# Bidirectional DeltaNet on Trainium2: the inverse's plain form turned by VectorE in blocks of 32, and the table's zeros written in another block

## The chip, the core and the metric

One core of a Trainium2 chip runs the whole program. The metric is device time in microseconds (us); the time before is the median of three runs. All numbers are float32.

## What is computed

The kernel is one layer of a hybrid diffusion backbone on 128 context tokens and 512 latent tokens of width 1024: a token mixer (a bidirectional gated DeltaNet with 8 heads of 128, beside a bidirectional Mamba-2 SSD with 32 heads), merged by gates, then a hierarchical mixture of experts. The change touches the inverse in the DeltaNet and, in the merge, a write of zeros. For each head, direction and chunk of 64 tokens the reference solves a unit triangular system:

```python
lmat = jnp.where(strict, jnp.einsum("bhnik,bhnjk->bhnij", kb, k) * decay, 0.0)
tinv = lax.linalg.triangular_solve(eye + lmat, jnp.broadcast_to(eye, lmat.shape), left_side=True,
                                   lower=True, unit_diagonal=True)
u = tinv @ (v * beta[..., None])
w = tinv @ (kb * jnp.exp(gc)[..., None])
...
v_new = u_c - jnp.einsum("bhck,bhkv->bhcv", w_c, S)
o = jnp.einsum("bhck,bhkv->bhcv", qg_c, S) + jnp.einsum("bhij,bhjv->bhiv", attn_c, v_new)
S = S * glast_c[..., None, None] + jnp.einsum("bhck,bhcv->bhkv", kdec_c, v_new)
```

The kernel works with chunks of 128 instead. The experts' results go to a table `yd` in DRAM, from which each token later gathers its two rows; places that no expert writes must hold zeros.

## The kernel before

The program is a sequence of blocks: condition, statistics, ssd, deltanet, merge, route, experts, combine. Within a block each engine has its own hand-written order of work, and engines wait for each other by semaphores (`wait_ge`). An engine works strictly through its own list.

**DeltaNet block** (`deltanet`, from L572). There are 10 units: 5 tiles of 128 tokens in two directions, forward (units 0 to 3 and 8) and backward. They go in three groups, `GROUPS = [(0, 4), (4, 4), (8, 2)]`: two of four units (128x512 elements) and one of two (128x256). A head is `inverse` and then `chain`, the scan over the tiles. While head h is inverted, the projections, convolutions and turns of head h+1 are fitted in between; on TensorE the function `between` holds them, on VectorE and ScalarE they stand in `inverse`.

The inverse doubles the size of solved diagonal blocks in six levels. It starts from blocks of 2, made on VectorE (`first_blocks`, `add_one`); level l joins two of size 2^(l+1). `D_` holds the plain form and `DT` the turned form. A level needs both:

- TensorE: `blocks_X` (L774, in the last level L776) multiplies the matrix by `D_` into PSUM, a 64x64 product for each half of a unit. VectorE's `mask_X` (L1296, for group 2 L1301 as well; last level L1292) masks it into X. TensorE's `blocks_DT` (L789, last level L791) multiplies X and `DT` and adds into a PSUM tile that L868 has filled with the first `DT`. ScalarE's `keep_DT` (L1046) copies that to `DT`.
- The plain form: `turn_D` (L806) turns the first `DT` on TensorE, and ScalarE's `keep_D` (L1039) copies it to `D_`. In each level but the last, `blocks_D` (L799) forms the same product turned, and `add_D` (L1282, VectorE) adds it to `D_` for groups 0 and 1. For group 2 ScalarE's `keep_D` copies it.

A level on TensorE is, for g = 0, 1, 2: `blocks_DT`, `blocks_D`, a piece of other work (`fill(l, g)`); then `blocks_X` of the next level for group 0, `fill(l, 3)`, groups 1 and 2, `fill(l, 4)`. The fills are the projections of the next head (L692 latent columns, two of eight k-slices a piece; L695 context columns), `turn_o` in level 0, `turn_v` in level 1, `turn_k` in level 3 (all three L712), and `sums` (L726).

On VectorE the order of `inverse` is:

```python
convolve(h, V)
for l in range(LEVELS):
    mask_X(h, l)            # add_D(h, l, 0) stands before its group 2
    if l < LEVELS - 1:
        add_D(h, l, 1)
    ...                     # level 0: silu, normed, begin, gated; 1: convolve; 2: silu, mask_att; 3: convolve; 4: silu, keep_kn
```

`convolve` is L1221 and L1223, `silu` L1232 and L1233, `mask_att` L1306 to L1309, `normed` L1314, `gated` L1319 and L1320, `keep_kn` L1251. `turn_o` on TensorE waits for `normed`, and `gated` for `turn_o`.

SP loads the four slices of w_in of later heads (L650) in `load`, up to one head and a half ahead.

**Merge block** (`merge`, from L1976). For 8 column blocks TensorE multiplies hT, oT and yT by weights (L2074 latent, L2078 context), and in blocks 1 to 4 also two slabs of w_ada each (L2054). SP's queue holds the weights (L2006), the slabs (L2009) and, after the loads of its second turn, the zeros: 64 partitions of a small zero tile written repeatedly to all of `yd` (L2029, 16 MB). ScalarE waits for that write at its end.

Of the kernel before, what the change touches and what calls it, by code (L numbers as in the profile page):

```python
# [11 lines left out]
ALU = mybir.AluOpType  # L12
AX = mybir.AxisListType

P = 128
# [3 lines left out]
D = 1024  # L19
# [25 lines left out]
LEVELS = 6  # L45
# [104 lines left out]
def build(nc, x_prompt, x_sample, state_gdn, state_ssd, c, c_ctx, w_ada, b_ada, w_in, gdn_conv_w, gdn_conv_b,  # L150
# [32 lines left out]
    with top:  # L183
# [10 lines left out]
        with mix_stack:  # L194
# [5 lines left out]
            with bulk:  # L200
# [19 lines left out]
                stage(deltanet, bank, cst, C, hT, ST, cwT, vecT, half, shared, oT, levels, w_in, w_gdn_out, state_gdn, new_gdn, kept)  # L220
                wo = kept[:, :].rearrange("p (k n) -> p k n", k=KD)
                wo_in = [sem(f"wo_in{n}") for n in range(2)]
                stage(merge, bank, yd, hT, oT, yT, mT, shared, cT, ada, w_ada, b_ada, w_in, w_gdn_out, w_ssd_out, kept, wo, wo_in, w_o)
# [348 lines left out]
def deltanet(nc, sb, sem, bank, cst, C, hT, ST, cwT, vecT, half, shared, oT, levels, w_in, w_gdn_out, state_gdn, new_gdn, kept):  # L572

    own = ExitStack()
    with own:
# [11 lines left out]
        cw = S("cw", [P, TAPS, 3])  # L587
        cb = S("cb", [P, 3])
# [37 lines left out]
        HALF = P // 2  # L626
# [12 lines left out]
                 "g_bm", "g_seg", "g_dec", "g_KQ", "g_att", "g_attm", "g_D2", "g_Dturn", "g_Dkept", "g_Dadd", "g_X", "g_Xkept", "g_DT", "g_DTkept",  # L639
                 "g_KS", "g_QS", "g_R", "g_qs", "g_vnew", "g_vn", "g_vd", "g_O", "g_SU", "g_state", "g_osum", "g_qsadd", "g_oss", "g_osc",  # L640
                 "g_on", "g_oturn", "g_head", "g_dve", "g_pool", "g_zg", "g_pad")
# [4 lines left out]
        with nc.Block() as block:  # L646
# [38 lines left out]
            def _(pe):  # L685
# [75 lines left out]
                def blocks_X(h, l, g):  # L761

                    u0, m = GROUPS[g]
                    if l == 0:
                        pe.wait_ge(s["g_Dkept"], 8 * h + g + 1)
                    elif g < 2:
                        pe.wait_ge(s["g_Dadd"], 10 * h + 2 * l + g - 1)
                    else:
                        pe.wait_ge(s["g_Dkept"], 8 * h + l + 3)
# [23 lines left out]

                def blocks_D(h, l, g):

                    u0, m = GROUPS[g]
                    for u in range(m):
                        for c in (same(u0 + u), other(u0 + u)):
                            last = pe.matmul(tiles4(xdv(g))[c, u, c], DT[c, u0 + u, c], X[c, u0 + u, c], start=True, stop=True, skip_group_check=True)  # L799
                    last.then_inc(s["g_Dturn"], 1)  # L800

                def turn_D(h, g):

                    u0, m = GROUPS[g]
                    for u in range(m):
                        last = pe.transpose(xdv(g)[:, u * P:(u + 1) * P], DT[:, u0 + u, :], C(C_ID))  # L806
                    last.then_inc(s["g_Dturn"], 1)
# [46 lines left out]
                def inverse(h, par, first=False, more=True):  # L854
# [17 lines left out]
                    for l in range(LEVELS):  # L872
                        inner = l < LEVELS - 1
                        for g in range(3):
                            blocks_DT(h, l, g)
                            if inner:
                                blocks_D(h, l, g)
# [2018 lines left out]
```

## Time and profile before

| | us |
|---|---|
| median of 3 runs | 2194.84 (2194.12 to 2198.97) |
| span of the profiled execution | 2190.1 |
| around the span, to the median | 4.7 |
| TensorE busy in it | 2001.6 (91%) |
| VectorE | 1030.6 (47%) |
| ScalarE | 493.6 (23%) |
| GpSimd | 279.8 (13%) |

A busy TensorE is not TensorE at its peak, since the ends of matmuls are modelled. In the profile PE is TensorE's matmul, PEld its weight load (which overlaps it), DVE VectorE, ACT ScalarE, POOL GpSimd, SPq SP's queue. The DeltaNet block's inverses lie between 664 and 1303 us of the span, the merge block from 1333 us on. One float32 matmul gives two records or more.

### The profile page before, as it was taken

What the parts mean: (1) busy time and instruction counts of PE and PEld (TensorE: products, weight loads), DVE (VectorE), ACT (ScalarE), POOL (GpSimd) and SP (SyncE); (2) the same over time, 40 slices, a digit from 0 to 9 for tenths busy, and PEclk for the clock granted to TensorE, in tenths of its full rate; (3) what the DMA queues carried; (4) which work ended last, traced back from release to release, by engine and by line L of the source; (5) the groups of instructions that cost most, each with busy time, mean ns of one, the idle gap of its engine ahead of it and who ended that gap; (6) DMA issues with size and microseconds to landing.
All of it is one profiled execution on the core that took longest, in us unless ns stands there. A gap on an engine that the chain in (4) does not pass through costs nothing. (4 is left out here: it accounts for less than half of the span.)

```text
span 2190.1 us, 33298 instructions
## 1 busy us (share of the span) xinstructions
PE 2001.6 (91%) x13714; PEld 1170.0 (53%) x13714; DVE 1030.6 (47%) x1998; ACT 493.6 (23%) x1211; POOL 279.8 (13%) x333
## 2 busy tenths in 40 slices
PE   4999999999989999999999979996899994899985
PEld 2554545545456666666666665553455544444432
DVE  4656566565656666666676561000000266222224
ACT  1323314233222333333333331000000000111111
POOL 0030020200210210211101100000000010321202
PEclk8999999999989999999999999998999995899998
DMA  9121201211010110110101014498530444899983
GB/s 320 55 68 48 58 10 49 68 49 39 11 33 12 44 30 16 45 31 16 42 10 39 2 47 145 148 249 207 197 86 12 166 194 192 289 357 420 419 343 149
DMA packets 173670, 258.23 MB, mean 118 GB/s; under 512 B 14695, under 2 KB 142504, under 8 KB 159184
## 3 DMA queue, kind: packets, MB, share of 16 engines
q1 hardware_dynamic: 163608, 235.43, 32.2%
q0 software_dynamic: 8096, 15.75, 2.0%
q10 hardware_dynamic: 1816, 4.93, 0.6%
q8 instruction: 109, 1.79, 0.3%
q14 instruction: 41, 0.34, 0.0%
HBM read 229.55 MB, written 39.10 MB: 123 GB/s over the span
## 5 line engine op out<-in xcount | busy, mean ns | idle before, releaser
L692 PE MATMUL bank<-hT,shared 128*128 128x512 f32 x368 | 179.0, 614 | 0.0
L1532 PE MATMUL bank<-hT,shared 128*128 128x512 f32 x352 | 159.7, 608 | 9.3 <-DVE xT L1908 9.3
L1586 PE MATMUL bank<-kept,hT 128*128 128x512 f32 x320 | 149.6, 604 | 0.0
L2101 DVE SCALAR_TENSOR_TENSOR prod<-gth,bank 128x512 f32<-128x512 f32 x16 | 11.0, 688 | 267.2 <-PE bank L2074 267.2
L1532 PEld LDWEIGHTS bank<-hT,shared 128*128 128x128 f32 x352 | 66.9, 195 | 86.5 <-issue 86.3
L2074 PE MATMUL bank<-yT,wm 128*128 128x512 f32 x256 | 111.2, 592 | 0.0
L1046 ACT COPY DT<-bank 128x512 f32<-128x512 f32 (+1 forms) x120 | 61.8, 515 | 200.5 <-PE bank L799 199.5
L2074 PE MATMUL bank<-hT,wm 128*128 128x512 f32 x224 | 97.9, 595 | 3.1 <-DVE prod L2103 3.1
L1282 DVE TENSOR_TENSOR D_<-D_,bank 128x512 f32<-128x512 f32 x80 | 55.0, 687 | 93.9 <-PE bank L799 93.9
L692 PEld LDWEIGHTS bank<-hT,shared 128*128 128x128 f32 x368 | 63.6, 190 | 54.8 <-issue 50.0
L1586 PEld LDWEIGHTS bank<-kept,hT 128*128 128x128 f32 x320 | 57.5, 189 | 62.6 <-issue 60.4
L1223 DVE SCALAR_TENSOR_TENSOR conv<-padded,cw,conv 128x644 f32<-128x644 f32 x96 | 86.3, 899 | 3.4
L1855 DVE SCALAR_TENSOR_TENSOR kept<-spadded,scw,kept 128x644 f32<-128x644 f32 x96 | 85.4, 890 | 3.4
L789 PEld LDWEIGHTS bank<-DT,kept 64*64 64x64 f32 x1600 | 56.6, 135 | 53.7 <-DVE kept L1301 24.4
L2074 PEld LDWEIGHTS bank<-yT,wm 128*128 128x128 f32 x256 | 48.6, 190 | 61.2 <-issue 61.2
L789 PE MATMUL bank<-DT,kept 64*64 64x64 f32 x1600 | 72.1, 225 | 9.9 <-DVE kept L1296 6.5
L2520 PE MATMUL bank<-ring,xgT 128*128 128x512 f32 (+1 forms) x192 | 78.6, 600 | 2.4 <-DMA ring<-in_w_exp_up_dram 2.4
L2668 DVE SCALAR_TENSOR_TENSOR eh<-eth,bank 128x256 f32<-128x256 f32 x22 | 9.3, 421 | 142.9 <-ACT eth L2643 142.9
L1803 POOL TENSOR_TENSOR kept<-xt,dter 128x512 f32<-128x512 f32 x32 | 39.9, 1266 | 280.8 <-ACT xt L1713 227.8
L1296 DVE TENSOR_TENSOR kept<-bank,negm 128x512 f32<-128x512 f32 (+1 forms) x120 | 68.7, 595 | 14.3 <-PE bank L774 13.3
L2254 PE MATMUL bank<-kept,shared 128*128 128x512 f32 x160 | 71.1, 605 | 2.1 <-PEq L1998 2.1
L2074 PEld LDWEIGHTS bank<-hT,wm 128*128 128x128 f32 x224 | 42.0, 190 | 57.1 <-issue 57.1
(438 smaller groups left out, 3702.6 us busy)
## 6 DMA issues: line engine op xcount, KB each, us to landing
shared<-in_w_in_dram SPq DMA_DIRECT2D x58, 512.0 KB, 5.5
kept<-in_w_ada_dram SPq DMA_DIRECT2D x8, 2048.0 KB, 12.8
yd<-mzero SPq DMA_DIRECT2D x1, 16128.0 KB, 97.5
ring<-in_w_exp_gate_dram SPq DMA_DIRECT2D x12, 1024.0 KB, 13.6
ring<-in_w_exp_up_dram SPq DMA_DIRECT2D x12, 1024.0 KB, 17.7
ring<-in_w_exp_down_dram SPq DMA_DIRECT2D x12, 1024.0 KB, 19.1
kept<-in_w_exp_down_dram SPq DMA_DIRECT2D x10, 1024.0 KB, 16.8
aw<-in_w_ada_dram SPq DMA_DIRECT2D x8, 1024.0 KB, 23.6
```

Source lines behind the costliest of these rows:

```text
L692: last = pe.matmul(bank[LATB[j]][:, :], wof(j)[:, k, :], hT[:, k, SEQ:T], start=(k == 0), stop=(k == KD - 1), skip_group_check=True)
L789: last = pe.matmul(tiles4(dtv(g))[c, u, c], X[c, u0 + u, c], DT[c, u0 + u, c], start=(g == 2), stop=(g == 2 or l == LEVELS - 2), skip_grou ...
L1046: act.copy(DT[:, u0:u0 + m, :], tiles4(dtv(g))).then_inc(s["g_DTkept"], 1)
L1223: ins = STT(out=to, in0=x[:, k:k + CW], scalar=cw[:, k, j:j + 1], in1=to, op0=ALU.mult, op1=ALU.add)
L1282: TT(out=D_[:, u0:u0 + m, :], in0=D_[:, u0:u0 + m, :], in1=tiles4(xdv(g)), op=ALU.add).then_inc(s["g_Dadd"], 1)
L1296: ins = TT(out=X[:, u0:u0 + m, :], in0=tiles4(xdv(g)), in1=mask, op=ALU.mult)
L1532: pe.matmul(bank[a][:, :], wn(n)[:, k, :], hT[:, k, SEQ:T], start=(k == 0), stop=(k == KD - 1))
L1586: last = pe.matmul(bank[Z][:, :], hT[:, k, t * P:(t + 1) * P], wz[:, k, :], start=(k == 0), stop=(k == KD - 1), skip_group_check=True)
L1855: ins = STT(out=c3, in0=padded[:, n % 3, k:k + CW], scalar=cw[:, k, n:n + 1], in1=c3, op0=ALU.mult, op1=ALU.add)
L2074: last = pe.matmul(bank[j][:, :], W(at + k), src[:, k, SEQ:T], start=(k == 0), stop=(k == kk - 1))
L2254: last = pe.matmul(bank[2 * (t % 2) + h][:, :], mT[:, k, t * P:(t + 1) * P], wo[:, k, h * 512:(h + 1) * 512], start=(k == 0), stop=(k == K ...
L2520: last = pe.matmul(bank[2 + slot][at, :], xgT[:, slot, k, at], wgu[w][:, k, :, :], start=(k == 0), stop=(k == KD - 1))
```

## The change

In the DeltaNet inverse, `turn_D`, `blocks_D` and ScalarE's `keep_D` go, and `add_D` too. VectorE's own transpose, which turns every 32x32 block in place, writes `D_` instead: `turn_first` turns the first `DT` (three instructions ahead of the convolution of v), and a new `turn_D` turns the new `DT` in each level but the last. Groups 0 and 1 are read from PSUM behind `blocks_DT`; group 2 is read from `DT` behind ScalarE's copy. Up to level 3 the solved blocks are no larger than 32, so whole tiles are turned; in level 4 the blocks are 64, and just the one 32x32 quarter that is new is turned, from one range of 32 partitions to another (groups 0 and 1 one instruction each, group 2 two). ScalarE's `keep_DT` of groups 0 and 1 waits for the turn; the one of group 2 waits for TensorE alone.

The zero tile and the write of `yd` move from the merge block to the DeltaNet block. The tile is cleared on GpSimd at the block's start, and the write is issued by ScalarE after the chain of head 0, no longer by SP; ScalarE waits for it at the block's end.

```diff
@@ -761,12 +762,7 @@
                     u0, m = GROUPS[g]
-                    if l == 0:
-                        pe.wait_ge(s["g_Dkept"], 8 * h + g + 1)
-                    elif g < 2:
-                        pe.wait_ge(s["g_Dadd"], 10 * h + 2 * l + g - 1)
-                    else:
-                        pe.wait_ge(s["g_Dkept"], 8 * h + l + 3)
+                    pe.wait_ge(s["g_Dturn"], 18 * h + 3 * l + g + 1)
                     for u in range(m):
@@ -790,21 +786,6 @@
                             last = pe.matmul(tiles4(dtv(g))[a, u, b], X[b, u0 + u, a], DT[b, u0 + u, b], start=True, stop=True, skip_group_check=True)
                     last.then_inc(s["g_DT"], 1)
-
-                def blocks_D(h, l, g):
-
-                    u0, m = GROUPS[g]
-                    for u in range(m):
-                        for c in (same(u0 + u), other(u0 + u)):
-                            last = pe.matmul(tiles4(xdv(g))[c, u, c], DT[c, u0 + u, c], X[c, u0 + u, c], start=True, stop=True, skip_group_check=True)
-                    last.then_inc(s["g_Dturn"], 1)
-
-                def turn_D(h, g):
-
-                    u0, m = GROUPS[g]
-                    for u in range(m):
-                        last = pe.transpose(xdv(g)[:, u * P:(u + 1) * P], DT[:, u0 + u, :], C(C_ID))
-                    last.then_inc(s["g_Dturn"], 1)
@@ -866,15 +847,12 @@
                         pe.wait_ge(s["g_D2"], 3 * h + g + 1)
                         pe.matmul(dtv(g), C(C_ID), flat(DT[:, u0:u0 + m, :]), start=True, stop=False, skip_group_check=True)
-                        turn_D(h, g)
                     for g in range(3):
                         blocks_X(h, 0, g)
                     for l in range(LEVELS):
                         inner = l < LEVELS - 1
                         for g in range(3):
                             blocks_DT(h, l, g)
-                            if inner:
-                                blocks_D(h, l, g)
                             fill(l, g)
@@ -1033,16 +1011,12 @@
                         act.copy(att[:, par, BW, t0:t0 + m, :], xdv(b).rearrange("p (t a n) -> p t a n", a=2, n=P)[:, :, 1, :]).then_inc(s["g_att"], 1)
-                def keep_D(h, turn, g):
-                    u0, m = GROUPS[g]
-                    act.wait_ge(s["g_Dturn"], 18 * h + turn + 1)
-                    act.copy(D_[:, u0:u0 + m, :], tiles4(xdv(g))).then_inc(s["g_Dkept"], 1)
-
                 def keep_DT(h, l, g):
                     u0, m = GROUPS[g]
                     act.wait_ge(s["g_DT"], 18 * h + 3 * l + g + 1)
                     if l < LEVELS - 1:
-                        act.wait_ge(s["g_Dturn"], 18 * h + 3 * l + g + 4)
+                        if g < 2:
+                            act.wait_ge(s["g_Dturn"], 18 * h + 3 * l + g + 4)
                         act.copy(DT[:, u0:u0 + m, :], tiles4(dtv(g))).then_inc(s["g_DTkept"], 1)
@@ -1058,8 +1032,6 @@
                 def inverse(h, par, first=False, more=True):
                     n = h + 1
-                    for g in range(3):
-                        keep_D(h, g, g)
                     if not first:
@@ -1090,7 +1062,6 @@
                             if more and l == 4:
                                 raw(n, V)
-                            keep_D(h, 3 * l + 5, 2)
@@ -1132,12 +1103,16 @@
                 inverse(0, 0, first=True)
                 chain(0, 0)
+                act.wait_ge(s["g_blank"], 1)
+                act.dma_start(yd.rearrange("(p b) (c n) -> p (b c) n", p=SLOT, c=4),
+                              zero[0:SLOT, :].unsqueeze(1).broadcast_to([SLOT, NPLACE // SLOT * 4, D // 4])).then_inc(s["g_blankout"], 16)
                 for h in range(1, GH - 1):
                     inverse(h, h % 2)
                     chain(h, h % 2)
                 inverse(GH - 1, 1, more=False)
                 chain(GH - 1, 1, more=False)
                 squares_o(GH - 1)
+                act.wait_ge(s["g_blankout"], 16)
@@ -1186,6 +1161,7 @@
                 pool.memset(padded[:, :, :], 0.0).then_inc(s["g_pad"], 1)
+                pool.memset(zero[:, :], 0.0).then_inc(s["g_blank"], 1)
                 masks(0, 0)
@@ -1276,15 +1252,33 @@
                         TT(out=DT[:, u0:u0 + m, :], in0=D_[:, u0:u0 + m, :], in1=cst[:, C_ID:C_ID + 1, :].broadcast_to([P, m, P]), op=ALU.add).then_inc(s["g_D2"], 1)
-                def add_D(h, l, g):
+                def turn_first(h):
+                    for g, (u0, m) in enumerate(GROUPS):
+                        dve.wait_ge(s["g_D2"], 3 * h + g + 1)
+                        dve.transpose(flat(D_[:, u0:u0 + m, :]), flat(DT[:, u0:u0 + m, :])).then_inc(s["g_Dturn"], 1)
+
+                def turn_D(h, l, g):
                     u0, m = GROUPS[g]
-                    dve.wait_ge(s["g_Dturn"], 18 * h + 3 * l + g + 4)
-                    TT(out=D_[:, u0:u0 + m, :], in0=D_[:, u0:u0 + m, :], in1=tiles4(xdv(g)), op=ALU.add).then_inc(s["g_Dadd"], 1)
+                    if g < 2:
+                        src = tiles4(dtv(g))
+                        dve.wait_ge(s["g_DT"], 18 * h + 3 * l + g + 1)
+                    else:
+                        src = DT[:, u0:u0 + m, :]
+                        dve.wait_ge(s["g_DTkept"], 18 * h + 3 * l + g + 1)
+                    if l < LEVELS - 2:
+                        last = dve.transpose(flat(D_[:, u0:u0 + m, :]), flat(src))
+                    else:
+                        for u1, k in kinds(g):
+                            a = same(u1).start
+                            lo, hi = slice(a, a + QUAR), slice(a + QUAR, a + HALF)
+                            to, at = (hi, lo) if lowers(u1) else (lo, hi)
+                            last = dve.transpose(D_[to, u1:u1 + k, at], src[at, u1 - u0:u1 - u0 + k, to])
+                    last.then_inc(s["g_Dturn"], 1)
                 def mask_X(h, l):
                     for g, (u0, m) in enumerate(GROUPS):
                         if g == 2 and l < LEVELS - 1:
-                            add_D(h, l, 0)
+                            turn_D(h, l, 0)
                         dve.wait_ge(s["g_X"], 18 * h + 3 * l + g + 1)
@@ -1321,11 +1315,13 @@
                 def inverse(h, par, first=False, more=True):
                     n = h + 1
+                    turn_first(h)
                     convolve(h, V)
                     for l in range(LEVELS):
                         mask_X(h, l)
                         if l < LEVELS - 1:
-                            add_D(h, l, 1)
+                            turn_D(h, l, 1)
+                            turn_D(h, l, 2)
                         if l == 0:
@@ -1988,8 +1984,6 @@
         gth = S("gth", [P, 2, T])
         prod = S("prod", [P, 2, T])
-        zero = S("mzero", [P, D // 4])
-        zero_ready, yz_out = sem("m_zero"), sem("m_yz")
         SRC = ((0, KD, hT), (KD, KD, hT), (2 * KD, KD, oT), (3 * KD, KS, yT))
@@ -2024,10 +2018,6 @@
                             sp.wait_ge(aw_used, k + 1)
                             slab(k + 2)
-                    if n == 1:
-                        sp.wait_ge(zero_ready, 1)
-                        sp.dma_start(yd.rearrange("(p b) (c n) -> p (b c) n", p=SLOT, c=4),
-                                     zero[0:SLOT, :].unsqueeze(1).broadcast_to([SLOT, NPLACE // SLOT * 4, D // 4])).then_inc(yz_out, 16)
                     if n == SLABS - 1:
@@ -2043,7 +2033,6 @@
             def _(pool):
                 pool.memset(brow[:, :, :], 0.0).then_inc(b_blank, 1)
-                pool.memset(zero[:, :], 0.0).then_inc(zero_ready, 1)
@@ -2088,7 +2077,6 @@
                     act.wait_ge(m_done, 5 * n + 5)
                     act.activation(gth[:, :, 0:SEQ], bank[4][:, 0:2 * P].rearrange("p (j n) -> p j n", j=2), ACT.Tanh, scale=0.5).then_inc(m_tanh, 1)
-                act.wait_ge(yz_out, 16)
```

The argument lists of both functions and the lists of semaphores follow.

## Rows read from the trace of the kernel before

**Rows 1.** Busy time of each engine, third head of the DeltaNet block.

```profile
core 0: us, PE busy (x) PEld busy (x) DVE busy (x) ACT busy (x) POOL busy (x), PEclk, DMA share, GB/s
...
836.00:922.00 86.00, 83.39 (x952) 58.42 (x951) 56.06 (x127) 30.41 (x86) 13.04 (x21) 1.00 0.12 30
```

**Rows 2.** Order of time, SP and PE, merge: start, us, engine, line, xcount, idle before.

```profile
1426.86 0.65 SPq L2029 DMA_DIRECT2D yd<-mzero  x1
1464.83 56.14 SPq L2006 DMA_DIRECT2D wm<-in_w_in_dram  x2
...
1539.49 3.53 PE L2054 MATMUL bank<-kept,cT 128*32 128x512 f32 x16 [27.66 <-DMA kept<-in_w_ada_dram]
...
1544.40 1.92 PE L2054 MATMUL bank<-kept,cT 128*32 128x512 f32 x16 [1.38 <-DMA kept<-in_w_ada_dram]
```

**Rows 3.** Order of time, PEld, level 1 of the third head.

```profile
851.58 0.54 PEld L789 LDWEIGHTS bank<-DT,kept 64*64 64x64 f32 x16
852.04 0.55 PEld L799 LDWEIGHTS bank<-kept,DT 64*64 64x64 f32 x16
...
857.56 0.31 PEld L789 LDWEIGHTS bank<-DT,kept 64*64 64x64 f32 x8 [0.76 <-issue]
...
862.10 0.54 PEld L789 LDWEIGHTS bank<-DT,kept 64*64 64x64 f32 x16 [0.17 <-issue]
```

**Rows 4.** Order of time, DVE and ACT, the same head.

```profile
840.13 1.29 DVE L1296 TENSOR_TENSOR kept<-bank,negm 128x512 f32<-128x512 f32 x2 [1.15 <-PE bank L774]
...
845.67 0.28 DVE L1232 SCALAR_TENSOR_TENSOR shared<-th,conv 128x128 f32<-128x128 f32 x1
...
858.36 0.37 ACT L1046 COPY DT<-bank 128x256 f32<-128x256 f32 x1 [1.95 <-PE bank L799]
...
866.89 0.28 DVE L1232 SCALAR_TENSOR_TENSOR kraw<-th,conv 128x128 f32<-128x128 f32 x1
...
870.88 0.68 DVE L1296 TENSOR_TENSOR kept<-bank,negm 128x512 f32<-128x512 f32 x1
...
876.71 0.61 DVE L1221 TENSOR_SCALAR conv<-padded,cw,cb 128x644 f32<-128x644 f32 x1
...
880.93 1.28 DVE L1296 TENSOR_TENSOR kept<-bank,negm 128x512 f32<-128x512 f32 x2
```

**Rows 5.** Order of time, PEld, starts in the other levels of the same head.

```profile
840.88 0.55 PEld L789 LDWEIGHTS bank<-DT,kept 64*64 64x64 f32 x16 [0.23 <-DVE kept L1296]
...
847.59 0.53 PEld L712 LDWEIGHTS bank<-cst,gboth 128*128 128x128 f32 x5 [0.18 <-DVE gboth L1314]
...
868.15 0.31 PEld L789 LDWEIGHTS bank<-DT,kept 64*64 64x64 f32 x8
...
871.84 0.55 PEld L789 LDWEIGHTS bank<-DT,kept 64*64 64x64 f32 x16
...
881.66 0.54 PEld L789 LDWEIGHTS bank<-DT,kept 64*64 64x64 f32 x16 [0.49 <-DVE kept L1296]
...
889.87 0.54 PEld L791 LDWEIGHTS bank<-DT,kept 64*64 64x64 f32 x8 [0.54 <-DVE kept L1292]
```

**Rows 6.** Groups by line: busy us, mean ns of one, idle before and what ended it.

```profile
L799 PE MATMUL bank<-kept,DT 64*64 64x64 f32 x1600 | 67.3, 219 | 0.0
...
L1282 DVE TENSOR_TENSOR D_<-D_,bank 128x512 f32<-128x512 f32 x80 | 55.0, 687 | 93.9 <-PE bank L799 93.9
...
L806 PE MATMUL bank<-cst,DT 128*128 128x128 f32 x80 | 13.2, 281 | 0.0
```

**Rows 7.** As rows 1, three short stretches; the granted clock is third from the end.

```profile
1065.00:1068.50 3.50, 3.50 (x10) 2.79 (x10) 0.00 (x0) 0.78 (x2) 1.34 (x2) 0.52 0.52 127
...
1290.00:1293.50 3.50, 1.05 (x36) 0.99 (x35) 2.99 (x5) 0.00 (x0) 0.00 (x0) 1.00 0.00 0
1293.50:1297.00 3.50, 3.50 (x70) 3.39 (x68) 2.13 (x4) 1.70 (x4) 0.00 (x0) 0.52 0.00 0
```

**Rows 8.** DMA issues by line: count, KB each, us to landing.

```profile
yd<-mzero SPq DMA_DIRECT2D x1, 16128.0 KB, 97.5
```

**Rows 9.** Order of time, SP, foot of the second head.

```profile
802.38 30.36 SPq L650 DMA_DIRECT2D shared<-in_w_in_dram  x4
```

More of the change, by code:

```diff
@@ L219, in build @@
                 oT = sb("oT", [P, KD, T], F32, bulk)
-                stage(deltanet, bank, cst, C, hT, ST, cwT, vecT, half, shared, oT, levels, w_in, w_gdn_out, state_gdn, new_gdn, kept)
+                stage(deltanet, bank, cst, C, hT, ST, cwT, vecT, half, shared, oT, levels, w_in, w_gdn_out, state_gdn, new_gdn, kept, yd)
                 wo = kept[:, :].rearrange("p (k n) -> p k n", k=KD)
                 wo_in = [sem(f"wo_in{n}") for n in range(2)]
-                stage(merge, bank, yd, hT, oT, yT, mT, shared, cT, ada, w_ada, b_ada, w_in, w_gdn_out, w_ssd_out, kept, wo, wo_in, w_o)
+                stage(merge, bank, hT, oT, yT, mT, shared, cT, ada, w_ada, b_ada, w_in, w_gdn_out, w_ssd_out, kept, wo, wo_in, w_o)
             x1d = nc.dram_tensor("x1d", [T, D], F32, kind="Internal").ap()
@@ L569, in _, with deltanet @@
                                          op0=ALU.mult, op1=ALU.mult).then_inc(g_ready, 1)
-def deltanet(nc, sb, sem, bank, cst, C, hT, ST, cwT, vecT, half, shared, oT, levels, w_in, w_gdn_out, state_gdn, new_gdn, kept):
+def deltanet(nc, sb, sem, bank, cst, C, hT, ST, cwT, vecT, half, shared, oT, levels, w_in, w_gdn_out, state_gdn, new_gdn, kept, yd):
     own = ExitStack()
@@ L587, in deltanet @@
         cw = S("cw", [P, TAPS, 3])
+        zero = S("gzero", [P, D // 4])
         cb = S("cb", [P, 3])
@@ L625, in deltanet @@
         KQB = ((0, 2), (2, 2), (4, 1))
-        HALF = P // 2
+        HALF, QUAR = P // 2, P // 4
         lowers = lambda u: u < 4 or u == 8
@@ L638, in deltanet @@
                  "g_silu", "g_sq", "g_sumk", "g_sumq", "g_kturn", "g_vturn", "g_ssk", "g_ssq", "g_rn", "g_kn", "g_v", "g_knturn", "g_knT", "g_cur", "g_gm",
-                 "g_bm", "g_seg", "g_dec", "g_KQ", "g_att", "g_attm", "g_D2", "g_Dturn", "g_Dkept", "g_Dadd", "g_X", "g_Xkept", "g_DT", "g_DTkept",
+                 "g_bm", "g_seg", "g_dec", "g_KQ", "g_att", "g_attm", "g_D2", "g_Dturn", "g_X", "g_Xkept", "g_DT", "g_DTkept",
                  "g_KS", "g_QS", "g_R", "g_qs", "g_vnew", "g_vn", "g_vd", "g_O", "g_SU", "g_state", "g_osum", "g_qsadd", "g_oss", "g_osc",
-                 "g_on", "g_oturn", "g_head", "g_dve", "g_pool", "g_zg", "g_pad")
+                 "g_on", "g_oturn", "g_head", "g_dve", "g_pool", "g_zg", "g_pad", "g_blank", "g_blankout")
         s = {n: sem(n) for n in names}
@@ L1973, in skip, with merge @@
     TT(out=hv(ysum[:, t, :]), in0=hv(xt[:, t, :]), in1=dg[:, :].unsqueeze(2).broadcast_to([P, HG, SP_]), op=ALU.mult).then_inc(s["s_dx"], 1)
-def merge(nc, sb, sem, bank, yd, hT, oT, yT, mT, shared, cT, ada, w_ada, b_ada, w_in, w_gdn_out, w_ssd_out, kept, wo, wo_in, w_o):
+def merge(nc, sb, sem, bank, hT, oT, yT, mT, shared, cT, ada, w_ada, b_ada, w_in, w_gdn_out, w_ssd_out, kept, wo, wo_in, w_o):
     own = ExitStack()
```

## The prediction

> **What bounds the kernel now.** I read the shares of the engines by stretch first. In a middle head of the DeltaNet block TensorE is busy 83.4 of 86 us, VectorE 56.1 and ScalarE 30.4 [rows 1]; all middle heads look like this one. TensorE ends nearly every wait, so work taken from it is worth its time, as long as the other engines keep up. The same row shows DMA at 12%: there is room for a transfer.
>
> Then the view of the order of time over the merge block, for the zeros. SP issues the 16 MB of zeros at 1426.86. Its next loads, asked for at 1464.83, take 56.14 us to issue, the slabs of w_ada come behind them, and TensorE stands still for 27.66 and 1.38 us; the first slab's 16 matmuls then take 3.53 us and the next 1.92, since the clock had fallen to its lower level (1.2 GHz) [rows 2].
>
> Last, one head in order of time, level by level. I call T0 the start of a level's group-0 product into DT, T2 that of group 2. Level 1 runs T0 851.58, T2 857.56, next T0 862.10 [rows 3]: TensorE hardly waits. VectorE's own work of a level (a convolution, a silu) lies behind add_D of group 1; it runs from 876.71 to 880.93 in level 3 and is done only just in time, since the masked X follows at once and T0 comes 0.73 us after it [rows 4, 5]. So VectorE has no slack at the end of a level, though it is busy only 65% of the time.
>
> **The change, part by part.**
>
> Removed from TensorE: blocks_D (L799) and turn_D (L806). A block of four units costs 0.46 us (851.58 to 852.04) [rows 3], one of two units half, so 1.15 us a level, 5.75 a head; the turns are 13.2/8 = 1.65 us a head [rows 6]. Together 7.4 us a head, 59 us in all, if TensorE stays the bound.
>
> VectorE: add_D of 128x512 took 0.69 us [rows 6]. The turn that replaces it reads one tile instead of two; the trace has no VectorE transpose. Bounds: half the row (0.34, were it to pass two elements at a time) and twice it (1.37). I take 0.69, the row with the same PSUM source and size, and for group 2 half the columns, 0.42; the next instruction starts some 0.07 before one ends. The Trainium skill, "VectorE: DVE Perf Modes", section "The three transpose paths", gives 311 ns for 128x128 in bf16 and blocks of 32x32 only; no run here shows it; an estimate by that page, with 384 more columns at one a cycle, is 0.71 us, which would leave the sum as it is.
>
> New on the path are two things. First, turn_first: three transposes (0.62 + 0.62 + 0.42 = 1.65 us) in front of the convolution of v. Second, and dearer, **turn_D of group 2**. It waits for ScalarE's copy of DT of group 2, and stands in VectorE's queue ahead of the level's own work. Before, that work began right behind add_D of group 1, while TensorE still had a projection to do; group 2 went by ScalarE (L1039). Queued behind the waiting transpose now are silu of v, normed, begin and gated (level 0), the convolutions (1, 3), silu and mask_att (2), keep_kn (4), and behind each the mask that TensorE waits for.
>
> The copy of group 2 began 0.80 us after T2 with blocks_D between [rows 3, 4], so now 0.57; it takes 0.37, the wait 0.1, the turn 0.35, and after VectorE's work B come 0.73 us of mask. A level's rest is T2 + 2.15 + B. T2 comes 0.92 sooner (two blocks_D of four). Terms in us:
>
> - Entry: VectorE had 1.15 us idle before the first mask [rows 4]; turn_first takes 1.65: +0.5.
> - Level 0: T0 840.88, turn_o at 847.59, next T0 851.58 [rows 3, 5]. T2 at 5.98 - 0.92 = 5.06, as in level 1. turn_o now waits 1.4 (copy, turn) + 1.92 (silu and normed, 845.67 to 847.59 [rows 4, 5]) behind T2, at T0 + 8.4 instead of 6.7; what follows it is the same 4.0, which nearly keeps (gated, then the context columns of k: 3.9): 12.3 for 10.7, +1.6.
> - Level 1: 5.06 + 2.15 + 4.25 = 11.5 for 10.5, +0.9 (B a convolution).
> - Level 2: T2 868.15 - 862.10 = 6.05, less 0.92; B 866.89 to 870.88 = 3.99 [rows 4]: 11.3 for 9.7, +1.5.
> - Level 3: 5.13 + 2.15 + 4.22 = 11.5 for 9.8, +1.7.
> - Level 4: T0 881.66, next T0 889.87. T2 follows two products of 0.46 and one projection, T0 + 3.0; tanh of q stands before the copy, 2.5 to the end of the turn (now 32 columns a unit); sums, silu, keep_kn and mask some 2.9: 8.4 for 8.2, +0.2 (an estimate, good to half a microsecond).
>
> A middle head is 6.4 us longer: six of them 38.4. Head 0 has more to pay at entry (its VectorE had no idle: +1.7) and no turn_o in level 0 (-1.0): +5.0. Head 7 has no projections between; only entry, normed and mask_att move: +1.7. Sum: **45 us lost**, where 59 were to be won.
>
> **The clock.** TensorE now idles at each level's end: 2.1 us at entry, 3.1 before turn_o, then 2.1, 2.5, 3.4 and 2.2 (level 1: 2.15 + 4.25 less 0.23 + 0.16 + 1.91 + 1.32 + 0.7 of products, projection and v's turn). In the last head the engine was busy 1.05 of 3.5 us, and the next 3.5 us were granted 0.52, its lower level; after shorter idling at the foot of head 5 the same happened, at the foot of the others not [rows 7]. Half of 3.4 us is 1.7 us, and it falls on T0 to T2, where TensorE sets the time. Bounds: no fall and six a head. I take 3.3 of six, since the gaps lie on both sides of those two rows: 5.4 us a head, 33 for six, and 5 for the heads 0 and 7: **38 us**.
>
> **The zeros.** In the merge block the write goes: 27.7 + 1.4 and 1.6 for the slow slab [rows 2], **31 us won**. Bounds: 20 (another load late next) to 31. In the merge the slabs would be asked for at 1464.8 and are needed at 1512; 6.5 MB in 47 us, nothing is late. In DeltaNet ScalarE issues the write behind chain(0), some 0.65 us where it idles over 4 us; the memset on GpSimd is some 0.3 us and hidden. The write lasts 97.5 us [rows 8], beside head 1. SP asks for K, Q, V of the head after next (and then Z) from 802.38 to 832.7 [rows 9]; K is needed some 30 us after it was asked for. That cover hides it, and I cost it at nothing; without it the price is that of the third rival below. The Trainium skill, "DMA: Bandwidth & Descriptors", section "Issuing engines are not separate DMA queues", says that transfers of SP and ScalarE run on the same 16 engines and interleave. By it a 512 KB load would land in some 11 us instead of 5.5, still inside the cover, and the sum would not move.
>
> **Sum.** The profiled execution spans 2190.1 us; the median of the runs is 2194.8, 4.7 more. 2194.8 + 45 + 38 - 31 = 2246.8: **2247 us**.
>
> **Rivals.**
>
> - *The clock holds.* The gaps are short and blocks of 64x64 stand on both sides. For it: the last head had several idle stretches over 1 us at full clock. 2195 + 45 - 31 = 2209. Chance 0.25.
> - *The transposes cost double* (1.37 us). Then 1.65 more at entry and 0.27 in four levels, 2.7 a head, 22 in all: 2269. Chance 0.10.
> - *The zeros hold up the loads of DeltaNet.* For it: the 56.14 us row [rows 2]. Against: there both were in SP's queue, here one is in ScalarE's. If K of head 3 lands only when the zeros are out (asked at some 750, 98 us later is 848, needed at 832), 16 us: 2263. Chance 0.05.
> - *Faster: TensorE stays the bound in DeltaNet.* The mechanism is the removed TensorE work, its place each of 40 levels, its price -59 us, and it decides where a level's VectorE work still ends before TensorE's own; that needs turn_D of group 2 not to hold the queue. With the zeros: 2195 - 59 - 31 = 2105. The whole is faster than before as soon as a head loses under 3.9 us (31/8). The Trainium skill, "VectorE: DVE Perf Modes", section "Rules for kernel authors", calls VectorE's the fastest way for 32x32 turns. By that rule alone this is the outcome. The trace speaks against it: B ends just in time now and starts about 2 us later after the change. Chance 0.15, most of it for 2160 to 2190, where the level loss is half of mine and the clock holds.
> - *My forecast*, 0.45.
>
> **Range and chances.** The forecast's case runs 2230 to 2265 by the number of falls; the range takes in the clock that holds (down to 2203) and the dear transposes with more falls (up to 2280). 0.2% (4.4 us) is about what a measurement of this kernel tells from no change. Faster 0.15, same 0.03, slower 0.82.
>
> **What would show it.** In the changed profile: L799 and L806 gone; a transpose of 128x512 at 0.69 us; VectorE idle before the transpose of group 2, ended by ScalarE's L1046; TensorE waiting for L1296 before group 0 of each level, 2 to 3.5 us; a middle head of 92 us, 97 with the falls, for 86; a granted clock under 1.00 in heads 0 to 7; no wait at L2054 and a merge block 31 us shorter. Wrong if a head is shorter than 86 us, if the gaps are there but the clock stays at 1.00, or if the slabs of w_ada are still late.

## The result, and the profile after

| | before | after |
|---|---|---|
| median of the runs, us | 2194.48 (2191.02 to 2198.97, 4 runs) | 2268.36 (2267.14 to 2271.97, 4 runs) |
| span of the profiled execution | 2190.1 | 2265.3 |
| DeltaNet: SP's first state load to its first load for the merge | 677.3 | 785.7 |
| merge: that load to the load of w_o | 213.3 | 183.6 |
| TensorE busy | 2001.6 | 2008.0 |

The ratio is 1.0331, with a 95% interval of 1.03 to 1.0362: **3.3% slower**. The prediction was 2247, with a range of 2203 to 2280. The span grew by 75.2 us: DeltaNet +108.4, merge -29.7, the start of DeltaNet -4.0, the rest +0.5. The start is not the change's doing: the same kernel, run twice (experiments 1 and 8), began the block at 656.45 and at 650.18.

Look at the clock first. Busy time by stretch, after: the DeltaNet block, the third head, the stretch behind turn_o in level 0, those behind T0 of levels 2 and 4, and the start of the last level; then the stretch behind turn_o in the second head. Columns as in [rows 1].

```profile
652.00:1437.00 785.00, 654.23 (x5800) 441.61 (x5800) 461.62 (x1050) 218.38 (x613) 114.08 (x162) 0.89 0.18 44
861.00:962.00 101.00, 84.95 (x738) 56.76 (x737) 58.03 (x135) 28.03 (x78) 15.71 (x20) 0.88 0.09 25
874.42:878.40 3.98, 3.97 (x61) 3.63 (x61) 2.91 (x13) 0.00 (x0) 0.00 (x0) 1.00 0.02 4
889.67:893.20 3.53, 3.53 (x19) 2.06 (x20) 1.99 (x4) 0.71 (x2) 0.00 (x0) 0.52 0.02 5
915.27:918.80 3.53, 3.52 (x19) 2.10 (x20) 1.71 (x4) 0.59 (x1) 0.00 (x0) 0.50 0.00 0
926.78:933.80 7.02, 6.00 (x32) 4.85 (x33) 2.99 (x5) 2.53 (x7) 3.12 (x4) 0.54 0.53 128
...
772.95:776.93 3.98, 3.98 (x49) 3.69 (x50) 3.08 (x13) 0.00 (x0) 0.00 (x0) 0.60 0.90 189
```

And the same block before:

```profile
655.00:1333.00 678.00, 644.51 (x7486) 455.45 (x7484) 433.73 (x979) 238.96 (x677) 98.02 (x162) 0.99 0.10 27
```

A mean of 0.89 over 785 us, with levels of 1 and a half, is 2 x 0.11 x 785 = 173 us at 1.2 GHz; before it was 14. The work is less (5800 matmul records for 7486), yet TensorE is busy 10 us longer.

The order of time of PEld in the third head, after: the starts of groups and what ended the idle time before them.

```profile
864.60 0.54 PEld L785 LDWEIGHTS bank<-DT,kept 64*64 64x64 f32 x16 [2.03 <-DVE kept L1290]
...
874.42 0.53 PEld L713 LDWEIGHTS bank<-cst,gboth 128*128 128x128 f32 x5 [2.85 <-DVE gboth L1308]
...
878.41 0.54 PEld L785 LDWEIGHTS bank<-DT,kept 64*64 64x64 f32 x16
...
889.67 0.88 PEld L785 LDWEIGHTS bank<-DT,kept 64*64 64x64 f32 x16 [2.07 <-DVE kept L1290]
...
902.38 0.55 PEld L785 LDWEIGHTS bank<-DT,kept 64*64 64x64 f32 x16 [2.44 <-DVE kept L1290]
...
915.27 0.93 PEld L785 LDWEIGHTS bank<-DT,kept 64*64 64x64 f32 x16 [3.16 <-DVE kept L1290]
...
926.78 0.54 PEld L787 LDWEIGHTS bank<-DT,kept 64*64 64x64 f32 x8 [2.86 <-DVE kept L1286]
...
931.01 3.06 PEld L751 LDWEIGHTS bank<-kept 128*128 128x128 f32 x8 [1.21 <-ACT kept L993]
```

Six idle stretches a head, each ended by VectorE, where before TensorE waited at most 0.54 us at these places [rows 3, 5]. The last line is work in the chain that takes 3.06 us; before, the same eight loads took 1.59:

```profile
893.08 1.59 PEld L750 LDWEIGHTS bank<-kept 128*128 128x128 f32 x8 [1.26 <-ACT kept L1015]
```

DVE and ACT in the same head: the three first turns, the turns of level 0, and level 1 from its turn of group 2 to the mask.

```profile
858.12 1.62 DVE L1258 STREAM_TRANSPOSE D_<-DT 128x512 f32<-128x512 f32 x3
...
869.47 0.72 DVE L1269 STREAM_TRANSPOSE D_<-bank 128x512 f32<-128x512 f32 x1 [2.65 <-PE bank L785]
872.17 0.45 DVE L1269 STREAM_TRANSPOSE D_<-DT 128x256 f32<-128x256 f32 x1 [1.98 <-ACT DT L1020]
872.54 0.25 DVE L1208 SCALAR_TENSOR_TENSOR shared<-th,conv 128x128 f32<-128x128 f32 x1
...
884.37 0.45 DVE L1269 STREAM_TRANSPOSE D_<-DT 128x256 f32<-128x256 f32 x1 [1.99 <-ACT DT L1020]
884.74 0.57 DVE L1197 TENSOR_SCALAR conv<-padded,cw,cb 128x644 f32<-128x644 f32 x1
885.35 3.66 DVE L1199 SCALAR_TENSOR_TENSOR conv<-padded,cw,conv 128x644 f32<-128x644 f32 x4
888.93 1.28 DVE L1290 TENSOR_TENSOR kept<-bank,negm 128x512 f32<-128x512 f32 x2
```
```profile
871.76 0.37 ACT L1020 COPY DT<-bank 128x256 f32<-128x256 f32 x1 [0.90 <-PE bank L785]
```

Each turn of group 2 finds VectorE idle for 2 us, waiting for ScalarE's copy, and the level's own work starts only behind it: at 884.74 the convolution, at 888.93 the mask, at 889.67 TensorE. The groups by line give the durations, and what TensorE waited in all:

```profile
L1269 DVE STREAM_TRANSPOSE D_<-bank 128x512 f32<-128x512 f32 x64 | 45.9, 717 | 69.6 <-PE bank L785 69.6
...
L785 PE MATMUL bank<-DT,kept 64*64 64x64 f32 x1600 | 79.3, 245 | 73.5 <-DVE kept L1290 69.4
```

The merge block, in the order of time of SP, in the groups and in the DMA issues:

```profile
1569.24 1.00 SPq L2000 DMA_DIRECT2D wm<-in_w_in_dram  x2
```
```profile
L2043 PE MATMUL bank<-kept,cT 128*32 128x512 f32 x128 | 14.6, 595 | 0.0
```
```profile
shared<-in_w_in_dram SPq DMA_DIRECT2D x58, 512.0 KB, 6.3
...
yd<-gzero ACTq DMA_DIRECT2D x1, 16128.0 KB, 90.2
```

The load that took 56.14 us to issue, 131.6 us into the merge block [rows 2], takes 1.00 at the same place, and the matmuls on the slabs have no idle time before them.

The loads of w_in in DeltaNet did feel the write: the four of the second head, beside it, landed in a median of 16.2 us, the four of the third, behind it, in 4.7.

```profile
shared<-in_w_in_dram SPq DMA_DIRECT2D x4, 512.0 KB, 16.2
...
shared<-in_w_in_dram SPq DMA_DIRECT2D x4, 512.0 KB, 4.7
```

### The profile page after: what moved, and what is told of

Its sections match the earlier page's. It is cut to its first block and busy times, and to the rows that moved or that the text cites. A ratio compares the mean times of both kernels' runs of the same rounds, so it can differ in the third digit from the quotient of the medians.

```text
span 2265.3 us, 29907 instructions
## 1 busy us (share of the span) xinstructions
PE 2008.0 (89%) x12034; PEld 1154.2 (51%) x12034; DVE 1060.3 (47%) x2070; ACT 473.7 (21%) x1147; POOL 295.8 (13%) x333
## 5 line engine op out<-in xcount | busy, mean ns | idle before, releaser
L693 PE MATMUL bank<-hT,shared 128*128 128x512 f32 x368 | 203.2, 685 | 0.0
L1528 PE MATMUL bank<-hT,shared 128*128 128x512 f32 x352 | 156.8, 599 | 9.3 <-DVE xT L1904 9.3
L785 PE MATMUL bank<-DT,kept 64*64 64x64 f32 x1600 | 79.3, 245 | 73.5 <-DVE kept L1290 69.4
L785 PEld LDWEIGHTS bank<-DT,kept 64*64 64x64 f32 x1600 | 63.7, 153 | 128.9 <-DVE kept L1290 73.9
L1528 PEld LDWEIGHTS bank<-hT,shared 128*128 128x128 f32 x352 | 65.7, 192 | 84.8 <-issue 84.6
L693 PEld LDWEIGHTS bank<-hT,shared 128*128 128x128 f32 x368 | 70.3, 209 | 63.1 <-issue 57.8
L1123 POOL TENSOR_TENSOR rn<-ssum,half 128x5 f32<-128x5 f32 x16 | 19.4, 1214 | 497.4 <-DVE ssum L1215 497.4
L1269 DVE STREAM_TRANSPOSE D_<-bank 128x512 f32<-128x512 f32 x64 | 45.9, 717 | 69.6 <-PE bank L785 69.6
## 6 DMA issues: line engine op xcount, KB each, us to landing
yd<-gzero ACTq DMA_DIRECT2D x1, 16128.0 KB, 90.2
ring<-in_w_exp_gate_dram SPq DMA_DIRECT2D x12, 1024.0 KB, 12.7
```

What stands on the lines that cost most here:

```text
L693: last = pe.matmul(bank[LATB[j]][:, :], wof(j)[:, k, :], hT[:, k, SEQ:T], start=(k == 0), stop=(k == KD - 1), skip_group_check=True)
L785: last = pe.matmul(tiles4(dtv(g))[c, u, c], X[c, u0 + u, c], DT[c, u0 + u, c], start=(g == 2), stop=(g == 2 or l == LEVELS - 2), skip_grou ...
L1269: last = dve.transpose(flat(D_[:, u0:u0 + m, :]), flat(src))
L1528: pe.matmul(bank[a][:, :], wn(n)[:, k, :], hT[:, k, SEQ:T], start=(k == 0), stop=(k == KD - 1))
```

## The experiments

Eleven runs of nine kernels (8 and 9 repeat 1 and 6). Lengths of DeltaNet and merge are read as in the table above. "Zero products" are matmuls of the identity by the cleared zero tile, added to a PSUM tile; they change no value.

**1. The zeros alone** (the inverse as before).

> Only the zeros move to the DeltaNet block; the inverse is that of before. My theory (the zeros cost nothing beside head 1 and gave the merge block a stall of 29 us and a slow slab): 2194.5 - 30 = 2164 us, middle heads at 85.9 us as before, no wait at the slabs of w_ada. Rival (the zeros hold up the loads of the DeltaNet block, and the 25 us that the changed kernel lost beyond my sum are theirs): about 2190 us, with head 1 or 2 some 20 us longer than the others.

Measured: 2165.76 (2160.62 to 2166.32), ratio 0.9865 (0.983 to 0.9899). The merge is 182.8 us, 30.5 shorter. DeltaNet is 681.1, 3.8 longer, and all of that lies in the second head, beside the write (89.6 us for 85.8). In the repeat (8) the second head takes 89.6 again. Idle time of PEld in it:

```profile
792.33 0.30 PEld L693 LDWEIGHTS bank<-hT,shared 128*128 128x128 f32 x2 [1.29 <-issue]
...
802.30 0.36 PEld L790 LDWEIGHTS bank<-DT,kept 64*64 64x64 f32 x9 [2.32 <-issue]
```

The kernel before has no such stop in its second head. "issue" says that nothing the profile shows released them: neither another engine nor a load. The head by busy time (the DMA share is the last but one), and the one issue of SP in it that became slower (0.99 us before):

```profile
748.65:838.21 89.56, 85.09 (x951) 59.43 (x950) 56.48 (x128) 30.46 (x86) 13.04 (x21) 0.98 0.92 212
```
```profile
748.65 4.03 SPq L657 DMA_DIRECT2D kept<-in_state_gdn_dram  x2
```

**2. The inverse alone** (the zeros as before).

> Only the inverse is changed; the zeros are written in the merge block as before. My theory: all of the loss lies in the inverse, so 2268.4 + 30 = 2298 us, middle heads at 101 to 102 us. Rival (the zeros' place costs in the DeltaNet block): about 2275 us.

Measured: 2300.6 (2298.83 to 2303.35), ratio 1.049 (1.0455 to 1.0525). DeltaNet is 782.8 us long at a mean clock of 0.90. The first head takes 103.0 us, the two behind it 201.5 together; in the change, which began the block 5.0 us sooner, 105.6 and 201.7. So with the new inverse the write costs DeltaNet nothing that shows, and the 2.9 us by which the change's block is longer lie almost wholly (2.6) ahead of the write. The parts add up: 1.049 x 0.9865 = 1.035 for 1.033. The two edits hardly touch each other.

**3. The turn of group 2 last in each level.**

```diff
                         if l < LEVELS - 1:
                             turn_D(h, l, 1)
-                            turn_D(h, l, 2)
...
+                        if l < LEVELS - 1:
+                            turn_D(h, l, 2)
```

> The changed kernel with one thing altered: VectorE's turn of group 2 stands behind the level's own work (the convolution, silu and so on) and no longer ahead of it. My theory (the wait at the head of VectorE's queue is the whole loss): that work starts right behind the turn of group 1 again, a level is about 10.1 us (10.5 before the change), TensorE's idle stretches and with them the falls of the clock go, but entry keeps its 0.5 us; some 2145 to 2165 us. Rival (the loss is the transposes themselves and the fuller VectorE): hardly faster than the changed kernel, 2240 us or more.

Measured: 2178.99 (2175.27 to 2182.88), ratio 0.993 (0.9904 to 0.9957): 89 us faster than the change by moving one call, so its place in the queue is what costs. Yet it missed my range by 14 us, because now the turn itself comes late for the products X of group 2. PEld in levels 3 and 4:

```profile
883.92 0.31 PEld L770 LDWEIGHTS bank<-D_,kept 64*64 64x64 f32 x8 [1.44 <-DVE D_ L1269]
...
892.60 0.20 PEld L772 LDWEIGHTS bank<-D_,kept 64*64 64x64 f32 x4 [1.51 <-DVE D_ L1275]
```

**4. The change with zero products in front of five waits a head** (4 before level 0, 6 before turn_o, 4, 5 and 6 before levels 2 to 4).

```diff
+                def nothing(b, k):
+                    for _ in range(k):
+                        pe.matmul(bank[b][:, 0:256], C(C_ID), zero[:, :], start=False, stop=False, skip_group_check=True)
...
+                            if more and 1 <= l <= 3:
+                                nothing((6, 5, 5)[l - 1], (4, 5, 6)[l - 1])
```

> The changed kernel, but in TensorE's idle stretches (before the first product of levels 0, 2, 3 and 4 and before turn_o) it adds products with a tile of zeros into a bank that it owns, 4 to 6 of 0.43 us each. It leaves out nothing. My theory (the falls of the clock, 7 a head, are what the sum missed; each costs up to 1.7 us): five of them go in seven heads, some 2205 to 2225 us, middle heads 93 to 95 us, granted clock near 1.00. Rival (TensorE is simply late by the work that it waits for, the clock is a sign only): the added products win nothing, 2268 us or more.

Measured: 2232.5 (2230.4 to 2237.19), ratio 1.0178 (1.0142 to 1.0214). More work on TensorE made it 36 us faster. That misses my range by some 7 us: the block's clock is 0.95, and the last level, where no products were added, is what is left of it (below). The order of work is as late as in the change (TensorE still goes on when the mask is done, 0.35 to 0.68 us behind its last zero product, so the products delay nothing), so what is gained is clock. The levels of the third head ran at the full clock, which lets the order of work be read by itself:

```profile
861.00:913.00 52.00, 51.61 (x542) 34.77 (x542) 33.65 (x72) 12.90 (x27) 0.05 (x1) 1.00 0.01 2
```

PEld in that head:

```profile
861.20 0.54 PEld L785 LDWEIGHTS bank<-DT,kept 64*64 64x64 f32 x16 [0.37 <-DVE kept L1301]
...
873.40 0.54 PEld L785 LDWEIGHTS bank<-DT,kept 64*64 64x64 f32 x16
...
884.65 0.54 PEld L785 LDWEIGHTS bank<-DT,kept 64*64 64x64 f32 x16 [0.51 <-DVE kept L1301]
...
895.75 0.54 PEld L785 LDWEIGHTS bank<-DT,kept 64*64 64x64 f32 x16 [0.35 <-DVE kept L1301]
...
907.07 0.54 PEld L785 LDWEIGHTS bank<-DT,kept 64*64 64x64 f32 x16 [0.68 <-DVE kept L1301]
...
916.15 0.54 PEld L787 LDWEIGHTS bank<-DT,kept 64*64 64x64 f32 x8 [2.85 <-DVE kept L1297]
...
919.36 3.06 PEld L751 LDWEIGHTS bank<-kept 128*128 128x128 f32 x8 [1.25 <-ACT kept L1004]
```

T0 to next T0, in us:

| level | before | forecast | zero products | after |
|---|---|---|---|---|
| 0 | 10.7 | 12.3 | 12.2 | 13.8 |
| 1 | 10.5 | 11.5 | 11.25 | 11.3 |
| 2 | 9.7 | 11.3 | 11.1 | 12.7 |
| 3 | 9.8 | 11.5 | 11.3 | 12.9 |
| 4 | 8.2 | 8.4 | 9.1 | 11.5 |

Level 1 of the change followed no fall, and is as long as here. The others are 1.6, 1.6, 1.6 and 2.4 us longer. There were no zero products before the last level, and there the gap (2.85) and the slow L751 (3.06) are still there, at a low clock:

```profile
916.15:925.10 8.95, 7.83 (x40) 6.44 (x41) 2.99 (x5) 3.54 (x11) 3.12 (x4) 0.62 0.41 98
```

**5. The wait alone in the kernel before:** TensorE forms the plain form as ever, and VectorE, behind add_D of group 1, waits for ScalarE's copy of group 2. Nothing else is changed.

```diff
                             add_D(h, l, 1)
+                            dve.wait_ge(s["g_DTkept"], 18 * h + 3 * l + 3)
```

> The kernel before with one wait added and nothing else: behind add_D of group 1, VectorE waits for ScalarE's copy of DT of group 2, as the changed kernel does; TensorE's products and turns stay, no transpose is added. My theory (the wait is dear by itself): 1.7 us in level 1, about 2.4 in the levels 0, 2 and 3, 0.7 in level 4, so 9.6 us a head by the engines' order, and falls of the clock on top at some 1.4 us each (5 to 7 a head): middle heads at 100 to 105 us, 2310 to 2345 us in all. Rival (the transposes make the loss): within 20 us of before.

Measured: 2306.1 (2304.74 to 2306.6), ratio 1.0496 (1.0466 to 1.0526): 112 us slower without a single transpose, 4 us under what I had expected. The block's clock is 0.93; at the price of the clock worked out below, some 38 of its 111 us more are clock, the rest is the wait. The levels' own work waits 2.30 us, and TensorE for it (DVE, then PEld, third head):

```profile
890.88 0.61 DVE L1221 TENSOR_SCALAR conv<-padded,cw,cb 128x644 f32<-128x644 f32 x1 [2.30 <-ACT DT L1046]
```
```profile
895.85 0.54 PEld L789 LDWEIGHTS bank<-DT,kept 64*64 64x64 f32 x16 [1.79 <-DVE kept L1296]
```

**6. The turn of group 2 within the level's own work:** in levels 1 and 3 behind the third step of the convolution, in level 0 behind begin and before gated, in level 2 between the steps of mask_att, in level 4 before keep_kn.

```diff
                         if l < LEVELS - 1:
                             turn_D(h, l, 1)
-                            turn_D(h, l, 2)
+                        late = lambda: turn_D(h, l, 2)
...
+                                convolve(n, K, within=late)
```

> As the third experiment, but VectorE's turn of group 2 stands within the level's own work, where its copy has just landed: behind the third tap of a convolution, behind begin in level 0, between the masks in level 2, ahead of keep_kn in level 4. My theory: TensorE no longer waits for that turn (1.4 us in level 3, 0.5 in level 0, 0.2 in level 1 there), and with fewer falls of the clock a head wins 1 to 3 us: 2155 to 2172 us. Rival (the place within the work does not matter, since VectorE's sum of work sets the level): 2179 us as before it.

Measured: 2162.84 (2160.37 to 2165.77), ratio 0.9849 (0.9819 to 0.9879). The turns no longer wait (DVE, levels 0 and 1). TensorE waits at most 0.17 us at T0 of levels 1 to 3; 2.03 us are left at entry, 0.92 before level 4 and 1.68 before the last level.

```profile
846.82 0.44 DVE L1272 STREAM_TRANSPOSE D_<-DT 128x256 f32<-128x256 f32 x1
...
856.48 0.44 DVE L1272 STREAM_TRANSPOSE D_<-DT 128x256 f32<-128x256 f32 x1
```

The same instructions as in the change, in another order: 106 us apart.

**7. The same with three zero products before level 0** (where 2.03 us of idle time was left).

> As the kernel of the run before it, with three products with a tile of zeros (1.3 us) on TensorE where it waits for the first mask of a head (1.6 us). My theory (each idle stretch of 1.6 us and more can cost a fall, 1.4 us): 5 to 12 us faster than that kernel. Rival (such a stretch is too short to matter): no difference that can be measured.

Measured: 2163.88 (2160.58 to 2166.76), ratio 0.9853 (0.9822 to 0.9884). A miss: no difference. The idle time at entry fell to 0.37 us and nothing came of it, since it had set off no fall there: from it to the last level the third head of experiment 6 was granted 1.00 with the gap as well, and the mean clock of the block is 0.94 in both. Not every gap of 2 us costs clock.

**8 and 9. The zeros alone, and the turn within, once more, in the same runs.**

> The kernel of the zeros alone once more, in the same runs as the next one. 2165.8 us before; expected within 3 us of that.

> The new inverse with its turn of group 2 placed within VectorE's own work, once more. It had a middle head of 85.1 us where the kernel of the zeros alone has 85.8, seven times, less 2 to 3 us dearer in the first head and 4 in the last. Theory (the two inverses are then worth the same, what TensorE is spared goes in entry waits and in slower clock): within 4.4 us of the kernel of the zeros alone. Rival (the spared TensorE work shows): over 4.4 us faster than it.

Measured: 2165.47 (2164.31 to 2168.18) and 2161.6 (2159.32 to 2165.91), ratios 0.9853 (0.9815 to 0.9891) and 0.9836 (0.9798 to 0.9875). 3.9 us apart, as the theory says, but only just, and 2.9 the other time with the same sign: the new inverse, well placed, is perhaps 3 us better than the old, though the intervals overlap. The 59 us that TensorE was spared don't show. In the kernel before, the chain's first loads (L750) took 1.59 us; here (the third head of experiment 6, from the start of the last level) they take 3.06, and they and what follows run at the low clock:

```profile
885.68:894.50 8.82, 7.80 (x40) 6.49 (x41) 2.28 (x5) 3.15 (x10) 3.62 (x4) 0.61 0.52 131
```

**10. As 7, and three zero products before the last level.** They go to the bank of group 0, behind ScalarE's copy of it.

```diff
+                            if more and l == 4:
+                                pe.wait_ge(s["g_DTkept"], 18 * h + 13)
+                                nothing(0, 3)
```

> The turn of group 2 placed within VectorE's work, the zero products at entry, and three more zero products before the last level, where TensorE stood idle 1.68 us and the next 9 us were granted 0.61. Theory (that fall is set off by this gap, and costs a head 2.5 us: last level's start to the first step of the chain took 7.4 us for 4.8): seven heads, 12 to 18 us faster than the kernel without them, 2144 to 2151 us, and the clock of the DeltaNet block at 0.98 or more. Rival (the fall comes from the sparse work of the last level itself, or the products only delay it): within 5 us of 2162.

Measured: **2148.4** (2138.26 to 2150.67), ratio 0.9755 (0.9713 to 0.9798), the fastest of all, 13 to 16 us under experiments 6, 7 and 9, as forecast. DeltaNet is 662.5 us long. The clock of the block is 0.97, where I had said 0.98 or more. The chain's first loads are back at 1.59 us:

```profile
886.93 0.54 PEld L787 LDWEIGHTS bank<-DT,kept 64*64 64x64 f32 x8 [0.45 <-DVE kept L1299]
...
890.15 1.59 PEld L751 LDWEIGHTS bank<-kept 128*128 128x128 f32 x8 [1.26 <-ACT kept L1003]
```

**11. As 4, and five zero products before the last level.**

> The changed kernel with zero products in front of every wait as before, and five more before the last level, where three of the spells of low clock a head were left. Theory (what the clock costs beside the order of work is about 2.5 us a head more): 2210 to 2222 us, DeltaNet's clock at 0.98 or more; the rest over the kernel with the zeros alone (2166) is then the order of work alone, 45 to 55 us. Rival: within 5 us of 2232.

Measured: 2213.82 (2208.14 to 2220.26, 10 runs), ratio 1.0074 (1.0045 to 1.0103). Its DeltaNet block:

```profile
659.00:1387.00 728.00, 689.23 (x6210) 479.50 (x6208) 461.46 (x1050) 218.21 (x613) 113.91 (x162) 0.98 0.20 48
```

With this the loss splits. From the change to here only clock is won: 785.7 - 728.1 = 57.6 us, while the time at the lower level fell from 173 to 2 x 0.02 x 728 = 29 us. So a microsecond at 1.2 GHz cost 57.6/144 = 0.40 us here. Experiment 4 gives the same price: 39.5 us for the 98 from 173 down to 75. The change has 173 - 14 = 159 us more of it than the kernel before: **64 us**. What remains of the 108.4 is 44; some 3 of it lie in the first head, which took 105.6 us here and 103.0 in experiment 2, where the block began later. **About 41 us are the order of work.** The clock rows have two digits, which makes these sums uncertain by some 5 us.

Two readings that don't use the change's clock bear this out. Experiment 11 is 48 us slower than the zeros alone (45 to 55 expected), of which some 6 are the clock that is still lost in it: 42. And its middle heads take 92.3 to 92.6 us, one 94.2, where those of the zeros alone take 85.7 to 85.9, one 87.7: 6.5 us a head, for the 6.4 of the forecast. The middle heads of the change take 99.4 to 102.3 us, for 97.

## Why the prediction was right or wrong

**The direction and the mechanism held.** The turn of group 2 stands in VectorE's queue before the level's own work and waits 1.98 to 2.05 us (1.6 in level 4) for ScalarE; 2.3 us of wait alone do the same damage (experiment 5), and the same instructions in another order undo it (6).

**Order of work, 45 us: about 41 measured.** Levels 0 to 3 without the clock are 12.2, 11.25, 11.1 and 11.3 us for 12.3, 11.5, 11.3 and 11.5. Level 4 is 9.1 for 8.4; it was called an estimate, and the sums' wait for GpSimd (0.46 us before keep_kn's first step) was not in it. The gaps forecast for TensorE, 2.1, 3.1, 2.1, 2.5, 3.4 and 2.2, came out as 2.03, 2.85, 2.07, 2.44, 3.16 and 2.86.

**The transposes, 0.69 us: 0.717 measured** for 128x512 from PSUM, 0.446 for 128x256 from SBUF, 1.62 for the three first ones (forecast 0.42 and 1.65). The Trainium skill, "VectorE: DVE Perf Modes", section "The three transpose paths", led to an estimate of 0.71, and the trace agrees. That is also why the rival with transposes of 1.37 us is wrong, though its 2269 is the time that was measured: the right number by a mechanism that the rows deny.

**The clock, 38 us: about 64 measured.** This is the term that was mis-sized; the 4 us too many in the order of work hide a little of it. "I take 3.3 of six" rested on two stretches of the last heads [rows 7] (and 3.3 falls at 1.7 us are 5.6 us a head, not 5.4). In the third head there is a fall behind five of the six gaps, all but turn_o's; behind the gap before the last level the clock stays low for 7 us (0.54), a whole spell that I had counted as a fraction of a fall. And the forecast let a fall count on T0 to T2 alone; the last one lies on the last level and the chain, where L751 takes 3.06 us for 1.59. The five cost 1.6, 1.6, 1.6 and 2.4 us in the levels, and the last, by experiments 4 and 11 (18.7 us in seven heads), 2.7: 9.9 a head, where the sum had 5.4. With its 5 us for heads 0 and 7 that is 64 in all.

**The zeros, 31 us: 29.7 measured in the merge,** 30.5 by themselves. With the old inverse 3.7 us come back in the second head, which I had costed at nothing; in the change nothing of it shows (experiment 2). It was no load that came too late, as the rival had it: no idle time of TensorE in the second head of experiment 1 was ended by one, though the loads beside the write landed in 16 us instead of 4.7. The cover of 30 us held. The Trainium skill, "DMA: Bandwidth & Descriptors", section "Issuing engines are not separate DMA queues", says that transfers started by different engines run on the same 16 engines and interleave. The trace agrees: the loads of the change's second head slowed down beside the write, but the first two, asked for at 820.8, landed some 16 us later, while it still ran; and of SP's issues in experiment 1 beside it one alone was slower than before (4.03 us for 0.99), where behind the write in SP's own queue two loads took 56.14 us to issue [rows 2]. The estimate made from that page, 11 us to landing, was too low (16.2).

**The clock holds** (2209) fell: a mean of 0.89. Yet it is nearly what experiment 11 gives (2214), where zero products hold the clock. **TensorE stays the bound** (2105 to 2190) fell, and not for the change alone. With the turn moved, experiments 6, 7 and 9 (2162 to 2164) lie in the stretch from 2160 to 2190 that it was given most of its chance for, but by another way: the zeros alone are at 2166, and of the 59 us taken from TensorE some 3 show. Experiment 10 (2148) is 17 under the zeros alone, and its zero products are part of that. The Trainium skill, "VectorE: DVE Perf Modes", section "Rules for kernel authors", calls VectorE's the fastest way for 32x32 turns. Nothing here speaks against that, and the kernel was 3.3% slower: the rule prices the instruction, not the place where it waits.

The sum by what was measured: 2194.8 + 41 + 64 + 3 (the first head) - 29.7 - 3.5 (the earlier start of DeltaNet and the rest) = 2270, for 2268.4. It closes because the order of work was found as what remains; what stands by itself is experiment 11.

## What to carry to other kernels

Work taken from the bounding engine is worth its time only if what replaces it doesn't stand, waiting, in front of work that the same engine waits for: look in the other engine's queue for what is behind the new wait, and put it where its input has long been there. If TensorE gets a new gap at each step, let the upper bound have a fall of the clock for every one of them (five of six in the head shown), on whatever work follows the gap. And a gap that can't be closed can be filled with products that change nothing: here that was worth 55 us in the bad order and 14 in the good one.

## What the runs showed of the hardware

- A microsecond at TensorE's lower level cost 0.40 us of time, not half; that part of it falls on waits would explain that, but was not tried. The same idle time doesn't always bring a fall: after 2.85 us before turn_o the next 4 us were granted 1.00 in the third head and 0.60 in the second, where the work is the same and only the write runs beside it; after 2.07 us before level 2 the next 3.5 were granted 0.52. What tells them apart stays open, but it is not the length of the gap alone.
- With DMA at 92% beside the 16 MB write (its share in the second head of experiment 1), TensorE stopped twice, 1.29 and 2.32 us, for nothing that the profile shows; once more, in experiment 8, 1.17, 2.33 and 1.47. The change's second head has none but two of 1.50 us at the low clock, which its third head has too. The profile has a queue named "instruction" with one packet some every 10 us; the first two stops of either run end 2.3 to 2.5 us after one of its packets began. But the stop of 1.47 us has none near it, and the other five packets of the head bring no stop. That the write delayed TensorE's instructions is a guess that this leaves open, and it was not tried.
- The 16 MB of zeros took 90.2 us from ScalarE's queue, in DeltaNet, and 97.5 from SP's, in the merge.
- Left open: whether the turn of group 2, read from PSUM without waiting for the copy, would have made the wait short enough where it stands. It wasn't tried.
